# The opening of a hybrid decoder layer on eight cores: c loaded first, ada units among x's squares, the first in-projection unit computed chunk by chunk

### What is the reference?

```python
def trunk_layer(x, c, attend, w_ada, b_ada, g_pre_mix, w_in, ...):
    sh_m, sc_m, gt_m, sh_f, sc_f, gt_f = jnp.split((silu(c) @ w_ada + b_ada)[:, None, :], 6, axis=-1)
    h = rmsnorm(x, g_pre_mix) * (1 + sc_m) + sh_m
    q, k, v, gu, gv = jnp.split(h @ w_in, SPLITS, axis=-1)
    attn_out = attend(q, k, v)            # window 128, learned sinks, T5 relative bias
    gmlp_out, v_rows = gmlp_spatial_gate(gelu(gu), gelu(gv), gmlp_w_s, gmlp_b_s, gmlp_v_gain)
    merged = concat([rmsnorm(attn_out, g_attn_out), rmsnorm(gmlp_out, g_gmlp_out)])
    x = x + gt_m * rmsnorm(merged @ w_out, g_post_mix)
    h = rmsnorm(x, g_pre_ff) * (1 + sc_f) + sh_f
    f = square(relu(h @ w_ff1)) @ w_ff2
    return x + gt_f * rmsnorm(f, g_post_ff), k, v, v_rows
```

### What does the change do?

The transfer of c is issued first. On TensorE ada units 0 to 5 run among the sums of squares (one before every third chunk), the rest in pairs after them, and between the pairs the first in-projection unit is computed for each chunk of x as soon as it is modulated, from a tile of its own, `W0`, into five PSUM banks. VectorE's modulation is split to match. The table product comes right after the sums of squares, ScalarE instead of VectorE copies it out, and its skewed loads are issued when modulation ends; sinks, `vgain`, `wsT_f` and `mrep` follow them, and the 32 loads of the sample's sinks are one. The u and v units use five banks instead of four. k and v rows go out from two tiles of their own, which share no memory with the stored gMLP values. The gMLP transposes come two steps after their mix instead of one, the last in attention. One ada unit more runs in attention.

```diff
     def pos_ada(n):
-        return n if n < 16 else 17 + 2 * (n - 16) if n < 29 else 42 + n - 29
+        return n if n < 16 else 17 + 2 * (n - 16) if n < 28 else 40 + n - 28
 
     def pos_in(w):
-        return 16 + 2 * w
+        return 14 + 2 * w
 
     def pos_wo(i):
-        return 55 + i
+        return 54 + i
...
-    GSTEP = [7 + 3 * s_ for s_ in range(9)]
+    GSTEP = [5 + 3 * s_ for s_ in range(9)]
...
-    ADA_SLOT = {2 + 5 * i_ // 2: 29 + i_ for i_ in range(13)}
+    ADA_SLOT = {2 + 5 * i_ // 2: 28 + i_ for i_ in range(14)}
...
+        e.dma_start(out=cT, in_=cT_d.rearrange("p (a b) -> p a b", a=16)).then_inc(ld_cT, 16)
...
-        e.dma_start(out=cT, in_=cT_d.rearrange("p (a b) -> p a b", a=16)).then_inc(ld_cT, 16)
-        e.dma_start(out=wsT_f, in_=wsT_d).then_inc(ld_ws, 16)
-        e.dma_start(out=tri, in_=tri_d).then_inc(ld_ws, 16)
-        e.dma_start(out=blkm[0:64, :], in_=blkmask_d).then_inc(ld_mrep, 16)
-        for b_ in range(16):
-            e.dma_start(out=mrep[b_ * 4:(b_ + 1) * 4, :, :], in_=wsT_d[0:4, :, 0:4]).then_inc(ld_mrep, 16)
-        e.dma_start(out=vgain, in_=vgain_d.partition_broadcast(128)).then_inc(ld_row, 16)
-        e.dma_start(out=gAr, in_=gAr_d.partition_broadcast(128)).then_inc(ld_row, 16)
-        e.dma_start(out=gGr, in_=gGr_d.partition_broadcast(128)).then_inc(ld_row, 16)
-        e.wait_ge(mod_d, 16)
-        e.wait_ge(mod_a, 16)
         e.dma_start(out=tbl[0:32, :], in_=tbl_d).then_inc(ld_tab, 16)
         e.dma_start(out=oh[0:32, :], in_=oh_d).then_inc(ld_tab, 16)
-        e.dma_start(out=blk0, in_=blk0_d).then_inc(ld_tab, 16)
-        e.dma_start(out=sinkP, in_=sink_d.partition_broadcast(128)).then_inc(ld_tab, 16)
-        for j in range(4):
-            for g in range(8):
-                src = bass.AP(tensor=sink_d.tensor, offset=2 * g + j % 2, ap=[[0, 4], [1, 1]])
-                e.dma_start(out=sinkS[32 * j + g * 4:32 * j + g * 4 + 4, :], in_=src).then_inc(ld_sinkS, 16)
-        e.wait_ge(tab_v, 5)
+        e.wait_ge(a_ok, 2)
         e.dma_start(out=a_dr, in_=a_sb[0:16, :]).then_inc(st_a, 16)
         e.wait_ge(st_a, 16)
+        e.wait_ge(mod_x, 16)
+        e.wait_ge(mod_a, 16)
...
+        e.dma_start(out=sinkP, in_=sink_d.partition_broadcast(128)).then_inc(ld_sink, 16)
+        e.dma_start(out=sinkS, in_=sinkS_d).then_inc(ld_sink, 16)
+        e.dma_start(out=blk0, in_=blk0_d).then_inc(ld_sink, 16)
+        e.dma_start(out=vgain, in_=vgain_d.partition_broadcast(128)).then_inc(ld_vg, 16)
+        e.dma_start(out=wsT_f, in_=wsT_d).then_inc(ld_ws, 16)
+        e.dma_start(out=tri, in_=tri_d).then_inc(ld_ws, 16)
+        e.dma_start(out=blkm[0:64, :], in_=blkmask_d).then_inc(ld_mrep, 16)
+        for b_ in range(16):
+            e.dma_start(out=mrep[b_ * 4:(b_ + 1) * 4, :, :], in_=wsT_d[0:4, :, 0:4]).then_inc(ld_mrep, 16)
+        e.wait_ge(tab_v, 6)
         for j in range(4):
             e.dma_start(out=biasS[32 * j:32 * j + 32, :], in_=biasS1[0:32, j % 2, :]).then_inc(ld_bS, 16)
+        e.wait_ge(ld_bS, 64)
+        e.dma_start(out=gGr, in_=gGr_d.partition_broadcast(128)).then_inc(ld_row, 16)
+        e.dma_start(out=gAr, in_=gAr_d.partition_broadcast(128)).then_inc(ld_row, 16)
...
-        e.dma_start(out=kvT_out, in_=KVOUT).then_inc(st_kv, 16)
+        for ci in range(2):
+            e.dma_start(out=kvT_out[:, ci, :], in_=KVO[ci]).then_inc(st_kv, 16)
...
+            if n == 6:
+                e.dma_start(out=W0, in_=win_d[0], max_dma_last_dim=4096).then_inc(ld_W0, 16)
+        for w in range(1, 5):
+            in_load(w)
...
+        e.memset(a_sb[0:16, :], -NEG).then_inc(a_ok, 1)
+        def ada_pair(i):
             ada_evict(2 * i, 6)
             ada_evict(2 * i + 1, 7)
             e.wait_ge(ada_ev, 2 * i + 2)
             e.scalar_tensor_tensor(aM[:, 2 * i:2 * i + 2, :], modT[:, 16 + 2 * i:18 + 2 * i, :], 1.0,
                                    gT[:, 2 * i:2 * i + 2].unsqueeze(2).broadcast_to([128, 2, 17]), ALU.add,
                                    ALU.mult).then_inc(aM_ok, 1)
+        def modulate(i):
             for kc in (2 * i, 2 * i + 1):
                 tm = tmpa[kc % 2]
-                e.wait_ge(rbc_a, 4)
-                e.wait_ge(ld_x[kc], 16)
                 if kc >= 2:
                     e.wait_ge(mod_a, kc - 1)
                     e.wait_ge(mod_s, kc - 1)
...
                 e.tensor_tensor(bt(HT[:, kc, TP:TM]), bt(tmps), modT[:, kc, 1:17].unsqueeze(2).broadcast_to([128, 16, 4]),
                                 ALU.add).then_inc(mod_d, 1)
 
+        for i in range(3):
+            ada_pair(i)
+        e.wait_ge(rbc_a, 4)
+        modulate(0)
+        modulate(1)
+        ada_pair(3)
+        modulate(2)
+        modulate(3)
+        for i in range(4, 8):
+            ada_pair(i)
+            modulate(i)
...
+        ada_evict(16, 7)
+        e.wait_ge(ld_sink, 48)
+        e.tensor_scalar(nsinkP, sinkP, -1.0, None, ALU.mult).then_inc(tab_v, 1)
+        e.tensor_scalar(nsinkS, sinkS, -1.0, None, ALU.mult).then_inc(tab_v, 1)
+        e.tensor_scalar(mrow[0:1, :], ones_b[0:1, :], blk0[0:1, 0:1], -1.0, ALU.mult, ALU.mult).then_inc(tab_v, 1)
+        ada_evict(17, 7)
+        e.wait_ge(ld_T1, 256)
+        e.tensor_copy(biasP, T1[:, :, ::-1]).then_inc(tab_v, 1)
+        e.wait_ge(ld_S1, 256)
+        e.tensor_copy(biasS1[0:32, :, 0:128], S1[0:32, :, ::-1]).then_inc(tab_v, 1)
+        e.tensor_copy(biasS1[0:32, :, 128:132], S1n[0:32, :, ::-1]).then_inc(tab_v, 1)
+        ada_evict(18, 7)
...
-        e.wait_ge(st_gv, 16)
...
+                if s_ >= 2:
+                    gate_copy(s_ - 2)
...
+        def in_bank(g):
+            if g >= 5:
+                e.wait_ge(in_ev, g - 4 if g < G_FM else g - 3)
+            return ps[g % 5] if g < G_FM else ps[g % 4]
+        def first_unit(kc):
+            e.wait_ge(mod_d, kc + 1)
+            e.wait_ge(mod_a, kc + 1)
+            for p_, pr in enumerate(PAIRS):
+                for j, ti in enumerate(pr):
+                    o, n = TILES[ti]
+                    i = e.matmul(ps[p_][0:n, j * 256:(j + 1) * 256], HT[:, kc, o:o + n], W0[:, kc * 256:(kc + 1) * 256],
+                                 start=kc == 0 and j == 0, stop=kc == 15 and j == len(pr) - 1)
+                if kc == 15:
+                    i.then_inc(in_mm, 1)
+        e.wait_ge(silu_ok, 1)
         for kc in range(16):
+            if kc % 3 == 0:
+                ada_unit(kc // 3, 6 + (kc // 3) % 2)
+            if kc == 0:
+                e.wait_ge(cst_v, 2)
             e.wait_ge(sq_x, kc + 1)
             for gi, (o, n) in enumerate(SSG):
                 i = e.matmul(ps[gi][:, 0:n], ones_b, sqx[kc % 2][:, o:o + n], start=kc == 0, stop=kc == 15)
             i.then_inc(ssx_mm, 1)
-        e.wait_ge(silu_ok, 1)
-        for n in range(16):
-            ada_unit(n, 6 + n % 2)
-        e.wait_ge(ld_tab, 64)
-        e.matmul(ps[3][0:16, 0:128], tbl[0:32, :], oh[0:32, :], start=True, stop=True).then_inc(tab_mm, 1)
-        def in_bank(g):
-            if g == 0:
-                e.wait_ge(rbc_a, 3)
-            if g == 3:
-                e.wait_ge(tab_v, 5)
-            if g >= 4:
-                e.wait_ge(in_ev, g - 3)
-            return ps[g % 4]
+        e.wait_ge(ld_tab, 32)
+        e.matmul(ps[5][0:16, 0:128], tbl[0:32, :], oh[0:32, :], start=True, stop=True).then_inc(tab_mm, 1)
+        e.wait_ge(rbc_a, 3)
+        for i_ in range(3, 8):
+            ada_unit(2 * i_, 6)
+            ada_unit(2 * i_ + 1, 7)
+            if i_ == 3:
+                e.wait_ge(ld_W0, 16)
+            for kc in {3: (0, 1, 2, 3), 4: (4, 5, 6, 7)}.get(i_, (2 * i_ - 2, 2 * i_ - 1)):
+                first_unit(kc)
+        first_unit(14)
+        first_unit(15)
...
-                if s_ >= 1:
-                    gate_transpose(s_ - 1)
+                if s_ >= 2:
+                    gate_transpose(s_ - 2)
```

More of the change, by code:

```diff
@@ L43, in build_program @@
     sink_d = din("sinksP", [1, 16])
+    sinkS_d = din("sinksS", [128, 1])
     gT_d = din("gT", [128, 64])
@@ L105, in build_program @@
     tmps = sb("tmps", 45840, [64])
[L106 to L109, removed]
+    W0 = sb("W0", 47192, [UNITW], BF16)
+    tbl = sb("tbl", 50384, [16])
+    oh = sb("ohs", 50400, [128])
+    a_sb = sb("a_sb", 50528, [383])
     GVOUT = sb("GVOUT", 21520, [1024])
@@ L128, in build_program @@
     mrow = sb("mrow", 40040, [128], BF16)
[L129 to L134, removed]
+    wsT_f = sb("wsT_f", 38472, [8, 128])
+    tri = sb("tri", 39496, [128])
+    mrep = sb("mrep", 39624, [8, 4])
+    blkm = sb("blkm", 39656, [64])
+    S1 = sb("S1", 50912, [2, 128])
+    S1n = sb("S1n", 51168, [2, 4])
+    biasS1 = sb("biasS1", 51176, [2, 132])
     biasS = sb("biasS", 22544, [132])
@@ L140, in build_program @@
     blk0 = sb("blk0s", 22728, [1])
-    KVOUT = sb("KVOUT", 21520, [2, 192])
+    KVO = [sb("KVO%d" % i, o, [192]) for i, o in enumerate((2064, 3152))]
     MTA = sb("MTA", 40144, [9, 8, 128], BF16)
@@ L173, in build_program @@
```

(104 more changed lines are left out.)

### What did one profiled run look like?

The page is one execution under the profiler, slowest core; times in us unless marked ns, Lnnn a source line. Parts: engine busy times, 40 slices in busy tenths (PEclk is TensorE's granted clock), DMA queues, the critical chain, the costliest instruction groups (busy, mean ns, idle before and its releaser), DMA issues.

```text
span 1828.1 us, 30062 instructions; the slowest of 8 cores (1814.0 to 1828.1 us)
## 1 busy us (share of the span) xinstructions
PE 1473.3 (81%) x11348; PEld 813.5 (44%) x11348; DVE 603.7 (33%) x1475; ACT 423.7 (23%) x865; POOL 152.2 (8%) x196
## 2 busy tenths in 40 slices
PE   0311779897866899218999999999999999999993
PEld 0111668654544444004444444444444444444452
DVE  0043004434698100772210133142232332423354
ACT  0532103234466223352123100101101001010032
POOL 0001003200000000000000000000000000000025
PEclk9955889999555899558999999999999999999996
DMA  9599866857575444914544545445445454444139
GB/s 210 156 165 165 143 101 106 138 104 130 97 116 94 121 70 70 259 80 65 95 72 70 93 70 90 73 70 94 72 74 98 76 96 70 70 70 70 24 49 147
DMA packets 90492, 184.36 MB, mean 101 GB/s; under 512 B 6080, under 2 KB 12976, under 8 KB 90352
## 3 DMA queue, kind: packets, MB, share of 16 engines
q0 software_dynamic: 77488, 149.43, 51.1%
q1 hardware_dynamic: 10560, 24.09, 4.4%
q10 hardware_dynamic: 2304, 8.91, 1.2%
HBM read 304.54 MB, written 18.31 MB: 177 GB/s over the span
## 4 chain that ended last, share of the span: by engine, by line
PE 70%; DVE 9%; DMA 7%; issue 5%; SPq 4%; ACT 2%; POOL 1%; DVEq 0%; POOLq 0%; ACTq 0%
PE ps L1267 26%; PE ps L1278 26%; PE ps L1230 7%; PE ps L1088 5%; DMA ring<-wada_u 4%; PE ps L1095 3%; DVE S L625 2%; SPq L327 2%; DMA cT<-cT 1%; DVE rtm L707 1%; DVE tmpb L726 1%; DVE OT L710 1%; DMA S1n<-a_scr 1%; PE ps L1017 1%; ACT sqx L813 1%
## 5 line engine op out<-in xcount | busy, mean ns | idle before, releaser
L1267 PE MATMUL ps<-H2T,fring 128*128 128x512 bf16 (+1 forms) x3072 | 475.6, 318 | 36.8 <-ACT H2T L965 36.8
L1278 PE MATMUL ps<-HID,fring 128*128 128x512 bf16 (+3 forms) x3072 | 483.6, 319 | 0.0
L1267 PEld LDWEIGHTS ps<-H2T,fring 128*128 128x128 bf16 x3072 | 231.3, 98 | 280.8 <-issue 40.5
L1278 PEld LDWEIGHTS ps<-HID,fring 128*128 128x128 bf16 x3072 | 240.1, 99 | 236.3 <-issue 1.2
L753 DVE TENSOR_TENSOR ACC<-ps,ACC 128x512 f32<-128x512 f32 (+2 forms) x336 | 170.7, 532 | 242.2 <-PE ps L1278 242.2
L974 ACT ACTIVATE rl<-ps 128x512 f32<-128x512 f32 (+1 forms) x192 | 84.0, 471 | 690.8 <-PE ps L1267 690.4
L742 DVE TENSOR_TENSOR HID<-rl 128x512 bf16<-128x512 f32 (+1 forms) x192 | 97.2, 534 | 385.0 <-ACT rl L974 385.0
L1088 PE MATMUL ps<-ring,HT 128*128 128x256 bf16 (+1 forms) x1152 | 132.5, 278 | 2.7 <-DVE a_sb L534 2.7
L1088 PEld LDWEIGHTS ps<-ring,HT 128*128 128x128 bf16 (+1 forms) x1152 | 115.0, 101 | 18.6 <-issue 5.1
L430 POOL DMA_DIRECT2D fring<-wff_u x64 | 47.4, 741 | 899.4 <-PE ps L1267 366.0
L1017 PE MATMUL ps<-siluT,ring 128*128 128x17 bf16 x1344 | 41.5, 174 | 84.5 <-DMA ring<-wada_u 68.9
(11 more groups left out here) (173 smaller groups left out, 993.6 us busy)
## 6 DMA issues: line engine op xcount, KB each, us to landing
fring<-wff_u POOLq DMA_DIRECT2D x64, 1024.0 KB, 8.6
ring<-wada_u POOLq DMA_DIRECT2D x42, 1024.0 KB, 14.9
ring<-win_u POOLq DMA_DIRECT2D x13, 1024.0 KB, 10.7
XT<-xT SPq DMA_DIRECT2D x16, 608.0 KB, 31.6
xc<-xT SPq DMA_DIRECT2D x16, 544.0 KB, 12.2
yT<-OT ACTq DMA_DIRECT2D x16, 544.0 KB, 11.6
ring<-wout_u POOLq DMA_DIRECT2D x8, 1024.0 KB, 8.7
fring<-wada_u POOLq DMA_DIRECT2D x6, 1024.0 KB, 8.7
```

Source lines behind the costliest of these rows:

```text
L1267: i = e.matmul(ps[FBANK[(1, G)]][:, 0:n], w[:, kc, j % 2, :], H2T[:, kc, o:o + n], start=kc == 0, stop=kc == 15)
L1278: i = e.matmul(ps[FBANK[(2, G)]][:, 0:n], w[:, k8, (m % 4) * 128:(m % 4 + 1) * 128], HID[:, (g * 8 + k8) % 16, o:o + n], start=k8 == 0, st ...
```

### How long did it take before?

| | us |
|---|---|
| time, median of 3 (lowest to highest) | 1828.84 (1827.26 to 1834.97) |
| the profiled execution's time | 1829.67 |
| its span, slowest core (fastest core) | 1828.1 (1814.0) |
| PE busy | 1473.3 (81%) |
| DVE busy | 603.7 (33%) |
| ACT busy | 423.7 (23%) |
| PE, L1017 (ada units), busy; idle before | 41.5; 84.5 |
| PE, L1024 (sums of squares), busy; idle before | 12.5; 74.0 |
| PE, L1088 (in-projection, units 0 to 7), busy; idle before | 132.5; 2.7 |

### What was predicted before the run?

In the first 420 of 1828 us, w_ada's units waiting on transfers, then modulation and bias tables, set the pace; 62 gained by the third unit - 8 + 8 = 62 us, so 1767 us, range 1750 to 1787.

### What happened to the run time?

New time over old: 0.972, so faster.

The changed kernel takes 1778.11 us (1777.39 to 1778.82) against 1828.05 us; the ratio is 0.972, 95% interval 0.9694 to 0.9746, so 50 us or 2.8% faster.

What follows compares the result with a forecast made beforehand.

Steps and rivals of the forecast that it cites:

- The ada units end at about 154 instead of 170: Opening: with c first, the last ada unit comes at about 154 us instead of 169.8, bounded by transfers.
- the 7 us added to 82: Opening: 13.6 MB left at about 65 us take 82 us at 166 GB/s; 7 us added because both queues share engines.
- x's own stretch: Opening: the stretch in which x lands, credited with 271 GB/s, against 166 GB/s where the ring alone was served.
- The third unit starts at 180: In-projection: second unit runs 163 to 180, third starts at about 180 instead of 242.5 us; 62 us gained.
- I take back 8 us for transfers that no longer run ahead: After the third in-projection unit: W units, ada units, caches and tables must come at 166 GB/s; 8 us lost.
- Where it told how the gain could be lost: In-projection: ring, tables, caches stall units and VectorE's queued work delays gMLP gates; all 62 us return, 1840 us; slower 0.01.
- the 17 to 18 forecast: From the third in-projection unit on: each unit still takes 17 to 18 us.
- The tables' chain hides behind units two to four: In-projection: the bias tables' chain, about 35 us, no longer delays the third unit, which had waited 15.62 us.
- 8 us from the k and v rows and the transposes: k/v rows no longer wait for the store of v, about 5 us; gMLP transposes two steps late spare 3.
- the forecast's 5 and 3: TensorE: about 5 us from k/v rows not waiting for a store, 3 from transposes two steps late.

### Why was the prediction right in direction and range, and what it mis-sized?

The main cause: the third in-projection unit starts 63.2 us earlier (179.2 instead of 242.4 us), because the ada units no longer wait for c and because most of the first unit and the waits for the sinks and the bias table no longer stand between modulation and the units; 20.0 us of it are lost again by the ninth unit, most of them behind one chain of small loads; the stretch of k, v and q gives 8.9; the time falls by 50 us, from 1828 to 1778. The experiments show two parts of this: c's place, 15 us with nothing else changed, and the chain of small loads, 11 to 15 us lost. The first unit between the ada units and the earlier bias table can each be taken out alone at a loss of at most 1 us; no run takes out both, so how much the two bring together is open.

1. **The ada units end at about 154 instead of 170.** It was 149.9. The sum by transfers (13 units of 1 MB left at 65 us, at the 166 GB/s of a stretch in which the ring alone was served) came close: from 65 us to the landing of the last unit at 149.7 it took 85 us, so of the 7 us added to 82 for two queues sharing the engines 3 were needed. With c first and nothing else changed the kernel took 1811 to 1814 us, 15 less, and the last ada unit started 14.0 us earlier: c's place is the larger part of this gain. That the queues share the engines shows from 30 to 60 us: SyncE's queue had 55.0% of the engines' time and GpSimd's 48.9%, together the 1.04 of the window, at 253 GB/s. The 271 GB/s before, which the prediction called x's own stretch, was shared too (63.7% and 39.7%), with 1.87 of 8.14 MB on GpSimd's queue. The Trainium skill, in DMA: Bandwidth & Descriptors, section "Issuing engines are not separate DMA queues", says that transfers started by different engines run on the same 16 DMA engines and interleave; the trace agrees, by the shares just given.

2. **The third unit starts at 180.** It started at 179.2. The waits between the last ada unit and the third in-projection unit fell from 35.3 us (16.91, 2.73, 15.62) to 3.1 (0.95, 2.17), and what of the first unit lies there from 18.2 us of TensorE to 6.9: 43.5 together, measured 43.3. That the start was met to 1 us is in part luck: the last ada unit came 4 us earlier than forecast, and from there to the third unit it took 29.3 us and not 26, with 2.17 us of waiting for an eviction of the first unit and a second unit of 17.66 us. This step holds as a forecast of the start, but not as a gain of the time: the same 28 us won for the third unit alone in the kernel before, by taking the bias table off its path, brought 12 us in time; with the first unit put back in one piece the time stayed at 1779; and with the table's order undone it was 1770, better than with it.

3. **I take back 8 us for transfers that no longer run ahead.** This is the step that failed, in its size and in its cause. Measured were 20.0 us. The weights' own waits were 4.1 us of them. The larger part, 13.4 us, was the wait behind the gMLP values, and theirs for mrep, 16 tiny loads at the end of SyncE's queue: VectorE built Wblk ahead of the values, and mrep came at 238.8 us, 19 us after the first values were ready. On the seven other cores the longest of the waits ended with the ring's weights, but in GpSimd's program their load stood behind the held-up value groups. Building the two gMLP weights after the fifteenth value group, and nothing else, gave 1763.5 and 1767.2 us. Where it told how the gain could be lost, the prediction named operations put ahead of the values on VectorE (wsT, vgain, the table copies), but not mrep, and priced them at nothing in the sum; the wait was real, and cost about a fifth of the 63 us. The units themselves did not slow down: one with its ada unit took 16.75 us where nothing held it, less than the 17 to 18 forecast.

4. **The tables' chain hides behind units two to four.** It did, for TensorE: no wait for an ada unit's eviction until 255.6 us, although the chain took 46 us (first skewed load issued at 157.3, last copy done at 203.3) and not 35. But a chain that is hidden from one consumer still has a last link. With the wait for the sinks and tables put back (16.6 us, once, on the slowest core) the time fell to 1770 us. By the traces, TensorE's pause freed no ring slots, the DMA share fell from 1.03 to 0.75, and the 16 loads behind were issued in 13 us instead of 31. A wait for the tables, a wait for mrep and 17 us of the first unit replace each other: with the wait for mrep alone the kernel takes 1778 us, with the first unit late 1779, with the tables' wait 1770, and with none of the three 1763 to 1767.

5. **8 us from the k and v rows and the transposes.** Measured 8.9, from the two traces only. Gone are 5.23 us of waiting for the copy of k, which the store of the gMLP values had held back, and 0.99, 0.67, 0.67 and 1.02 us for the normalised gates, which are the forecast's 5 and 3. The last gate's 5.47 us are gone too, and 2.52 us for v, 0.49 for a gate and 5.58 for the scaled q have come instead. The waits together explain 5.5 of the 8.9 us. No run tells the parts apart.

The distance from the predicted 1767 to 1778 is the third step. The kernel with the weights built later came to 1763.5 and 1767.2 us, where the prediction had put this one.

### What carries over to other kernels?

When a change starts a stage earlier, list everything that the stage and the ones behind it take from the same queue, and forecast the landing of the last and smallest of them, not only of the big ones; in this kernel sixteen loads of 0.5 KB decided 11 to 15 us. On an engine that works in program order, put an operation whose input comes late right before its first reader: Wblk was wanted only at the first gate, and ahead of the values it held up all of them. And test parts of a change in pairs: computing the first unit between the ada units was worth about 1 us alone and about 14 with the wait for mrep removed.

### What did the runs show of the hardware that was not expected?

Small loads on one queue were slow while large ones filled the engines from another, already where they are issued: on the slowest cores one issue of an mrep load took 626 ns (median) while the DMA share was 0.75, the same at 0.30 with the first unit put back, and 1458 ns, up to 4643, while it was 1.03. The share is not all of it: one core of the changed kernel, at 1.09, issued them at a median of 776 ns. The Trainium skill, in DMA: Bandwidth & Descriptors, section "Rules for kernel authors", advises coalescing many small transfers into a large one; no run here tries that for mrep, but the 32 small loads of the sinks, which took 14 us to issue and ended a wait of 16.91 us, are one load in the changed kernel, issued in 0.65 us, and no longer hold the first unit. The change also moved them behind the tables, and no run tells the two apart.

The granted clock of the record and the pace of TensorE did not always agree. In the kernel with the first unit in one piece and the gMLP weights built later the record says 1.00 throughout the first unit, yet its 144 matmuls of 256 columns took 22.06 us, against 16.00 for those of a later unit (windows; the counts behind PE's busy time are matmuls):

```profile
155.00:160.00 5.00, 5.00 (x22) 2.80 (x23) 0.00 (x0) 0.00 (x0) 0.00 (x0) 1.00 1.08 155
160.00:165.00 5.00, 5.00 (x36) 3.14 (x35) 0.00 (x0) 0.00 (x0) 0.00 (x0) 1.00 0.84 115
165.00:170.00 5.00, 5.00 (x39) 3.39 (x38) 0.00 (x0) 0.00 (x0) 0.00 (x0) 1.00 1.04 159
...
180.00:190.00 10.00, 10.00 (x94) 8.96 (x93) 0.00 (x0) 2.03 (x5) 0.00 (x0) 1.00 0.45 138
```

That is 227 ns a matmul in the first 5 us, 128 to 139 in the next ten, and 106 later. The 106 ns go with a record of 1.00, the level of 2.4 GHz; at 1.2 GHz twice that, 213 ns, is an estimate, and 227 is near it. Ahead of the unit TensorE had worked 5.03 of 30 us (120 to 150 us) and stood 6.60 us. With c's transfer first and nothing else changed, the record is 1.00 from 90 to 150 us where the kernel before has 0.50, with TensorE as idle (5.03 and 4.48 of 30 us against 3.86 and 4.19), and the first unit behind it was no faster: 19.1 us of matmuls against 18.2. So the higher record is no cause of that kernel's 15 us. The Trainium skill, in TensorE: Matmul & The Clock Gate, section "Seeing it yourself", warns that records of the clock have been seen unreliable; this row agrees. Why the unit stays at about 130 ns after that, in its order of all groups for one chunk, is open.
